# A mixture-of-experts decoder: the 64-row expert of a three-expert group computed as two 32-row column tiles

**Trace summary.** The page is one execution under the profiler, slowest core; times in us unless marked ns, Lnnn a source line. Parts: engine busy times, 40 slices in busy tenths (PEclk is TensorE's granted clock), DMA queues, the critical chain, the costliest instruction groups (busy, mean ns, idle before and its releaser), DMA issues.

```text
span 1853.0 us, 21890 instructions
## 1 busy us (share of the span) xinstructions
PE 1761.6 (95%) x8320; PEld 815.8 (44%) x8320; DVE 606.6 (33%) x1259; ACT 390.6 (21%) x832; POOL 9.9 (1%) x22
## 2 busy tenths in 40 slices
PE   6999999999999999999979999999999999999995
PEld 3477767433233323333334877563333333333331
DVE  1774435322122212221276643452222222222224
ACT  1014403222122212221120333222212222222221
POOL 0000000000000000000000000000000000000000
PEclk9999998999999999999989999999999999999998
DMA  9997225786888688868669932458888887888680
GB/s 380 401 398 273 102 91 204 306 342 272 351 343 345 272 351 342 345 273 348 267 242 402 390 129 91 191 193 322 340 339 340 340 340 314 335 368 343 276 338 23
DMA packets 102103, 540.32 MB, mean 292 GB/s; under 512 B 8544, under 2 KB 8560, under 8 KB 51696
## 3 DMA queue, kind: packets, MB, share of 16 engines
q1 hardware_dynamic: 99760, 529.58, 71.3%
q0 software_dynamic: 2240, 9.35, 1.4%
HBM read 537.83 MB, written 1.06 MB: 291 GB/s over the span
## 4 chain that ended last, share of the span: by engine, by line
PE 84%; DMA 6%; DVE 4%; SPq 4%; issue 1%; ACT 1%; PEldq 0%; DVEq 0%; ACTq 0%
PE ps L604 82%; DMA ring<-in_w_exp_up 5%; SPq L504 3%; DVE parts L1257 1%; DMA ring<-in_w_ada 1%; ACT wide L1077 1%; PE ps L996 1%; PE ps L819 0%; SPq L565 0%; PE ps L664 0%; PE ps L999 0%; DVE wide L1573 0%; DVE wide L1434 0%; DVE bst L1442 0%; PE ps L781 0%
## 5 line engine op out<-in xcount | busy, mean ns | idle before, releaser
L604 PE MATMUL ps<-ring,mid 128*64 128x512 f32 (+2 forms) x2208 | 663.8, 611 | 25.1 <-DMA ring<-in_w_exp_up 21.6
L604 PEld LDWEIGHTS ps<-ring,mid 128*64 128x64 f32 (+2 forms) x2208 | 159.1, 131 | 518.4 <-issue 514.8
L604 PE MATMUL ps<-ring,small 128*64 128x512 f32 (+2 forms) x1280 | 310.8, 566 | 3.2 <-DMA ring<-in_w_ada 3.0
L604 PE MATMUL ps<-uT,ring 128*128 128x256 f32 (+1 forms) x1024 | 209.9, 363 | 3.5 <-ACT wide L1077 3.3
L604 PEld LDWEIGHTS ps<-uT,ring 128*128 128x128 f32 x1024 | 176.9, 196 | 32.1 <-issue 7.5
L1077 ACT ACTIVATE small<-ps 128x256 f32<-128x256 f32 (+2 forms) x150 | 61.1, 407 | 592.6 <-PE ps L604 579.2
L604 PEld LDWEIGHTS ps<-mid,wide 128*128 128x128 bf16 x1344 | 150.6, 145 | 54.5 <-issue 42.8
L604 PE MATMUL ps<-mid,wide 128*128 128x256 bf16 x1344 | 168.8, 277 | 1.3 <-ACT mid L1077 1.3
L1626 DVE TENSOR_TENSOR small<-small,ps 128x256 f32<-128x256 f32 x52 | 21.9, 421 | 434.1 <-ACT small L1077 434.1
L604 PEld LDWEIGHTS ps<-ring,small 128*32 128x32 f32 (+1 forms) x1280 | 70.7, 126 | 204.7 <-issue 195.2
L1635 DVE SCALAR_TENSOR_TENSOR wide<-ps,wslot,wide 128x512 f32<-128x512 f32 x104 | 78.1, 751 | 239.4 <-ACT wide L1077 239.4
(11 more groups left out here) (175 smaller groups left out, 816.2 us busy)
## 6 DMA issues: line engine op xcount, KB each, us to landing
ring<-in_w_exp_gate SPq DMA_DIRECT2D x128, 1024.0 KB, 10.0
ring<-in_w_exp_up SPq DMA_DIRECT2D x128, 1024.0 KB, 8.8
ring<-in_w_exp_down SPq DMA_DIRECT2D x128, 1024.0 KB, 9.5
ring<-in_w_ada SPq DMA_DIRECT2D x56, 1024.0 KB, 15.1
ring<-in_w_in SPq DMA_DIRECT2D x40, 1024.0 KB, 11.6
ring<-in_w_o SPq DMA_DIRECT2D x8, 1024.0 KB, 6.7
ring<-in_w_br_fox SPq DMA_DIRECT2D x4, 1024.0 KB, 15.0
ring<-in_w_br_dil SPq DMA_DIRECT2D x4, 1024.0 KB, 18.1
```

Source lines behind the costliest of these rows:

```text
L604: return nc.tensor.matmul(dst, lhsT, rhs, start=start, stop=stop, **kw)
```

**Timings so far.**

| quantity | value |
|---|---|
| median of 3 runs | 1850.2 us (1847.22 to 1850.25) |
| the profiled execution's own time | 1854.76 us |
| its span | 1853.0 us |
| PE busy | 1761.6 us, 95% of the span |
| DVE busy | 606.6 us, 33% |
| ACT busy | 390.6 us, 21% |
| HBM read | 537.83 MB |
| DMA over the span | mean 292 GB/s |

**Computes.**

```python
def swiglu(h, w_gate, w_up, w_down):
    return (jax.nn.silu(h @ w_gate) * (h @ w_up)) @ w_down

# moe: 64 experts with EXPERT_FF = 256, D_MODEL = 1024; each token goes to its top 8
# routed = sum over a token's experts of weight * swiglu(token, w_exp_gate[e], w_exp_up[e], w_exp_down[e])
...
    return routed + swiglu(h, w_sg, w_su, w_sd)
```

**Modification.** In the gate and up product and in the down product, the loop over experts becomes a loop over tiles that all have the smallest width of the group. In a pair nothing changes (the smallest width is 64). In a triple the 64-row expert becomes two tiles of 32 rows, at columns 0 and 32, which both stream that expert's weights; a step then has four matmuls of width 32 instead of one of width 64 and two of width 32. The release of a down slot is given by the last tile of its expert.

```diff
+        def tiles(widths):
+
+
+            w = min(widths)
+            return [(e, a, a + w) for e, (lo, hi) in enumerate(bounds(widths)) for a in range(lo, hi, w)]
+
         def bounds(widths):
...
                     for t in range(KT):
...
-                        for e, (a, z) in enumerate(cols):
+                        for e, a, z in tiles(widths):
                             m = mm(HB[a:z, :], xg[b][:, t, i % 2 * P + a:i % 2 * P + z],
                                    gu_view(gu[e][0])[:, :, t, :], t == 0, t == KT - 1, tile_position=(0, a))
...
                     for half in range(2):
                         for ft in range(2):
-                            for e, (a, z) in enumerate(cols):
+                            for e, a, z in tiles(widths):
                                 m = mm(YB[half][a:z, :], hT[:, ft * P + a:ft * P + z],
                                        down_view(down[e][0])[:, ft, half * 512:half * 512 + 512], ft == 0, ft == 1,
                                        tile_position=(0, a))
-                                if half and ft and e < len(widths) - 1:
+                                if half and ft and e < len(widths) - 1 and z == cols[e][1]:
                                     m.then_inc(ring_free[down[e][0]], 1)
```

**Estimate beforehand.** TensorE was taken to bound the expert loop, then the DMA: about 6.5 us saved twelve times in each layer, 156 us, plus some 5 us a layer, gives 1850 - 166, about 1684 us, range 1635 to 1765.

**Effect.** The edit saved 12.2% of the run time.

The changed kernel takes 1624.34 us (median of 4, 1619.79 to 1625.99) against 1850.12 us; the ratio is 0.8779, with a 95% interval of 0.8759 to 0.8799. The time is 226 us shorter, beyond the fast end of the predicted range.

The account below looks back on a forecast made before the run.

Parts of the forecast that it names:

- its first: Loop of experts: TensorE is busy without a gap and bounds the kernel; a pair and a triple take 45.99 us.
- 316 us of TensorE's work: Triples' products: 8.8 us less in gate and up, 4.4 us less in down, 316 us over 24 triples.
- the DMA would take over as the bound in the loop: Loop of experts: 15.73 million bytes for a pair and a triple need 36.8 us at 428 GB/s; TensorE needs about 32.8.
- The period before: Loop of experts, old kernel: a pair and a triple together take 45.99 us.
- The period after: Loop of experts, changed kernel: 39 to 40 us for a pair and a triple, gaps in the DMA included.
- The last period of each layer: End of each layer's loop: counted like the others, about 6.5 us saved twelve times in each layer.
- The first period: Start of each expert stage: the full ring gives some 5 us more a layer.
- the tiles might be slower: Triples' products: at a rate by columns, 16.4 us gate and up, 8.2 us down; about 1867 us; chance of slower 0.05.
- only two tiles might overlap: Triples' steps: only two tiles side by side, each step 1.7 us, about 1770 us; no chance of its own given.

**Why the prediction was wrong: the mechanism held, the sizes of its periods did not.**

The prediction forecast 1684 us, from 1635 to 1765, and the kernel takes 1624.3. It got the direction and the mechanism and gave too little of the gain: 166 us for 226. The step that failed most is its first, that TensorE is busy without a gap in the loop of experts and so takes 46.0 us for a pair and a triple: with its pauses for weights the kernel before took 47.9 us in the first layer and 47.4 in the second, and the change won this time back too.

**The cause of the gain.** A triple's 64-wide tile did not run beside its 32-wide tiles. Eight steps of (64, 32, 32) took 15.90 us of TensorE where eight steps of (64, 64) took 7.09; with four tiles of 32 they take 7.07. The down product went from 8.01 to 3.64 us. This is 13.2 us less for each of 24 triples, 316 us of TensorE's work, as forecast. That it is the mixture of widths, and not the third matmul or its weights, is shown by the old tiles in another order: with all steps of the 64-wide tile first and those of the 32-wide ones behind, the product took 14.02 us, twice a pair's (7.0 us for the 64-wide sweep, 7.1 for the 32-wide one), and the kernel 1803.7 us. Mixed widths cost twice over: the widths run one after the other (7 us), and each change of width adds 0.13 us (1.9 us for 14 changes). The Trainium skill, TensorEngine Tiling (Array Packing), Key Properties, says that a change of tiling mode drains TensorE, and that different tiles can work in parallel; the trace agrees, with those 0.13 us a change and with 64 instructions in 7.07 us.

**Why not all of it came.** The forecast said that the DMA would take over as the bound in the loop, and that is right. The loop's period, a pair and a triple, fell to 38.5 us on average and not to TensorE's 32.8, and the loop of the second layer shows a DMA share of 0.98 at 406 GB/s. With the second layer's expert loads halved, the changed kernel took 1561.9 us, and its period there was 32.9 us without a wait for weights. The lost time has two parts: in the second layer 43.6 us of waits, and 18 us in which TensorE ran at a lower granted clock behind them (a gate and up product took up to 10.0 us, not 7.07).

**Where the sum missed.** By the medians it is 60 us short; in the two profiled executions the loops and the last triples gain 227.6 us, 62 more than forecast. These 62 us are:

- *The period before, 37 us.* It was taken as 46.0 us, from a stretch without a pause. Three times in each layer the kernel before waits 2.6 to 4.4 us for weights and then runs the next product at a lower clock (17.5 to 18.9 us in place of 15.9). These pauses added 20.9 us to the first layer's loop and 15.7 us to the second's (543.05 and 537.81 us, less 11 periods of 45.98 us and a pair's 16.36 us). The waits stood in the profile's row of costliest groups, 21.6 us before a matmul on expert weights. With the second layer's loads halved, the kernel before took 1833.6 us, 16 us less, which shows that these pauses were on the path.
- *The period after, 11 us.* It was taken as 39.5 us, the middle of 39 to 40. The ten middle periods of a layer averaged 38.9 us. The sum behind it held nearly: at the 420 GB/s of the DMA's saturated stretches the 15.73 MB of a period take 37.5 us, and the gaps of the DMA cost 1.4 us more, where the forecast had 36.8 us and 2 to 3 us of gaps.
- *The last period of each layer, 11 us.* The forecast let the twelfth period be as long as the others. It took 33.5 and 34.6 us, close to TensorE's own 32.8, and the last triple waited 0.5 us in one layer and not at all in the other.
- *The first period, 3 us.* With a full ring it took 32.9 us in both layers, 6.6 us less than 39.5, where the forecast gave 5 us a layer without a row for it.

**The rivals.** That the tiles might be slower, 1867 us by the rate of 128-column matmuls (64 ns an instruction), failed: 512 columns took 7.07 / 64 = 0.11 us an instruction, not 0.26. A rate read off short matmuls said nothing about long ones. That only two tiles might overlap (1770 us) failed by the same row. Its price was off as well: twice a pair's step is 1.78 us and not the 1.7 it used, which gives about 1790 us.

**What the explanation doesn't cover in full.** The bytes are not the only thing about the DMA that binds. With the down product alone changed, TensorE would have needed 41.6 us a period and the DMA 37.1 at 424 GB/s, yet the kernel took 1788.6 us, 58 us less in place of the 105 that TensorE's work gave back. It waited for weights 22 times, 54.4 us in all: in one stretch the DMA had a share of 0.62 and 0.48 for 21 us, was then saturated, and TensorE waited 4.9 us. With the down loads halved in the changed kernel, the first layer's period was 35.4 us, and a pause of 4 to 5 us stayed in every fourth period, at a DMA share of 0.92. Both fit a ring whose slots come free late and in clusters. The trace shows how such a pause begins. SyncE issues the loads in order, and in the kernel before it issued two down loads, the second of them only when a triple's down product had ended at 447.66 us and freed its slot (issues of SyncE: start, from first to last, count):

```profile
435.72 12.38 SPq L504 DMA_DIRECT2D ring<-in_w_exp_down  x2
450.43 0.34 SPq L504 DMA_DIRECT2D ring<-in_w_exp_gate  x1
450.95 0.33 SPq L504 DMA_DIRECT2D ring<-in_w_exp_up  x1
...
453.32 0.33 SPq L504 DMA_DIRECT2D ring<-in_w_exp_up  x1
```

The six gate and up loads behind it went out without a wait for a slot, so their slots were free by then; yet from 442.0 to 447.5 us the DMA had a share of 0.00. The last of these seven loads landed at 469.14 us, and seven loads of 1 MB at 424 GB/s take 17.3 of the 21.5 us from 447.66 us on. The changed kernel, the one with the down product alone and the one with halved down loads show the same two down loads, some 9 us apart, ahead of six loads in a row. So a load that waits for its slot holds up those behind it. Another order of slots wasn't tried, so how much of the 5.7 us a period it alone would return stays open.

**What to carry to other kernels.**

Look at the widths of column tiles that are interleaved on TensorE: unlike widths run one after the other and pay for each change, so that splitting the wide tile into narrow ones, with the same operand streamed twice, can be nearly free. When work comes off the bounding engine, compute the gain from the real mean period before, pauses included (here 47.9 and 47.4 us, not 46.0), and add what the waits cost in clock. Price the first and the last rounds of a loop by themselves. Where buffers are released in groups, check not only the mean load of the DMA but how much of it must fit between a release and its next use.

**What the runs showed of the hardware.**

- Four 32-wide column tiles run fully side by side in f32 with 512 moving columns: a step of four matmuls takes 7.07 / 8 = 0.88 us. This is what one 128-wide f32 matmul of 512 columns takes, 13.97 us for 16 of them, 0.87 us each, in the first projections of the kernel before:

```profile
36.58 15.67 PE L604 MATMUL ps<-ring,uT 128*128 128x512 f32 x32 [2.24 <-DMA ring<-in_w_in]
...
55.94 13.97 PE L604 MATMUL ps<-ring,uT 128*128 128x512 f32 x32 [0.69 <-DMA ring<-in_w_in]
...
36.58:52.25 15.67, 15.66 (x32) 6.56 (x32) 9.56 (x11) 1.56 (x4) 0.37 (x1) 0.89 1.03 404
55.94:69.91 13.97, 13.97 (x32) 5.96 (x32) 10.36 (x10) 0.60 (x1) 0.00 (x0) 1.00 1.03 400
```

- The same 16 matmuls took 15.67 us behind a wait of 2.24 us, at a mean granted clock of 0.89, and 13.97 us at 1.00 (the rows above). In the changed kernel a wait of 4.28 us was followed by a product at a mean granted clock of 0.73, which took 9.57 us in place of 7.07. Waits of up to 1.8 us left the next product at 7.09 us. Among the longer ones the length alone doesn't decide: behind a wait of 2.33 us a product took 8.78 us, and behind one of 3.30 us it took 7.08.
- The DMA from memory into the ring held 406 GB/s over 440 us of the loop, and 419 to 430 GB/s in most of its saturated stretches. The Trainium skill, DMA: Bandwidth & Descriptors, Where 436 GB/s comes from, gives 435 GB/s as the ceiling of the ports; the saturated stretches agree, 1% to 4% below it.
